# Feed-forward input split from PSUM, squares moved to ScalarE, rope weights padded on the host

## The edit

In the feed-forwards ScalarE scales each chunk of the turned input from PSUM with its gain and rounds it in one activation (`high_norm`), and VectorE takes the same PSUM chunk, multiplies and subtracts in one instruction (`low_norm`). At the end VectorE only adds, and ScalarE sums the squares of each half (`ffn_residual`, and the loop at the end of ScalarE's `ffn`). WPAD comes whole from a host array (a new input, zeros and the 32 columns) through the sync queue into the third region of SLOT[3], ahead of w_uv. For the second attention VectorE makes XT2, and ScalarE then XT, from the same banks; TensorE's first product there waits for XT2 alone. The names ending in R are aliases of buffers and no instruction uses them.

```diff
@@ -144,19 +144,25 @@
         arena_at = -(-nc.sbuf_base // 32) * 32
         AR = sb("AR", [P, 18200])
 
+        def twin(name, shape):
+
+            at = -(-nc.sbuf_base // 32) * 32
+            x = sb(name, shape)
+            return x, nc.alloc_sbuf_tensor_at(name + "_R", shape, F32R, offset=at)
+
         ARH = nc.alloc_sbuf_tensor_at("ARH", [P, 17408], F32R, offset=arena_at)
         ps = ctx.enter_context(nc.psum_tensor("ps", [P, 8, 512], F32))
         CT = sb("CT", [P, NCONST])
-        SLOT = [sb(f"SLOT{s}", [P, 4096]) for s in range(4)]
+        SLOT, SLOTR = zip(*(twin(f"SLOT{s}", [P, 4096]) for s in range(4)))
         H = sb("H", [P, NT, D])
         XS = sb("XS", [P, NT, D])
-        XT = sb("XT", [P, KC, S])
-        XT2 = sb("XT2", [P, KC, S])
+        XT, XTR = twin("XT", [P, KC, S])
+        XT2, XT2R = twin("XT2", [P, KC, S])
         V = sb("V", [P, NT, D])
-        OT = sb("OT", [P, KC, S])
+        OT, OTR = twin("OT", [P, KC, S])
         ROWG = sb("ROWG", [P, D])
         GCOL = sb("GCOL", [P, P])
-        WF = sb("WF", [P, KC, 16])
+        WF, WFR = twin("WF", [P, KC, 16])
         SS = sb("SS", [P, 16])
         RS = sb("RS", [P, 16])
         BF = sb("BF", [P, 16])
@@ -199,7 +205,7 @@
         QRAW = arena(9056, 2, S)
         COS = arena(9568, 2, S)
         SIN = arena(10080, 2, S)
-        WPAD = arena(10592, KC, 96)
+        WPAD = view(SLOT[3][:, 2 * D:2 * D + KC * 96], KC, 96)
         KVA = arena(11360, NT, 768)
         CKT = arena(12896, 2, S)
         CQT = arena(13408, 6, S)
@@ -395,7 +401,7 @@
             sp.dma_start(POSI[0:96, :], a["positions"].to_broadcast([96, S])).then_inc(sem("pos_here"), 16)
             fill(1, (slot(1, 4, QR), w_dq[:, 0:4, :]))
             fill(2, (slot(2, 4, QR), w_dq[:, 4:8, :]))
-            fill(3, (slot(3, 2, D), w_uv))
+            fill(3, (WPAD, rows(a["w_krope"], 0, 96)), (slot(3, 2, D), w_uv))
             qk(rows(w_uq, 0, 192), w_uk[:, :, 0:P])
             with T.loop("mla", PAIRS - 1) as i:
                 qk(dyn(w_uq, i * 192 + 192, 192), w_uk[:, :, ds(i * P + P, P)])
@@ -504,7 +510,7 @@
                     m.then_inc(full["v"][b], 1)
                     T.add(free["v"][b])
 
-            def turned(src, n_chunks, banks=(0, 1, 2, 3)):
+            def turned(src, n_chunks, banks=(0, 1, 2, 3), reader="v", freer="v"):
 
                 pe.wait_ge(sem("xs_ready"), T.next(sem("xs_ready")))
                 for g in range(n_chunks // 2):
@@ -515,11 +521,11 @@
                         m = pe.matmul(ps[:, b, n_ * P:(n_ + 1) * P], src[:, n_ % 2, k * P:(k + 1) * P], DG[:, n_ % 2, :], start=True, stop=True)
                         if n_ < 3:
                             first(m)
-                    m.then_inc(full["v"][b], 1)
-                    T.add(free["v"][b])
-
-            def norm_t():
-                turned(H, KC)
+                    m.then_inc(full[reader][b], 1)
+                    T.add(free[freer][b])
+
+            def norm_t(reader="v"):
+                turned(H, KC, reader=reader)
                 evacuated(0, 1, 2, 3)
 
             def cols(X, t, k):
@@ -619,7 +625,7 @@
                 return [(l(0), r(0)), (l(0), r(1)), (l(1), r(0))]
 
             def ffn(l):
-                norm_t()
+                norm_t("a")
                 evacuated(0, 1, 2, 3)
                 flush()
                 pe.wait_ge(sem("xh_ready"), T.next(sem("xh_ready")))
@@ -729,8 +735,9 @@
 
             ffn(0)
 
-            norm_t()
-            pe.wait_ge(sem("wpad_here"), T.next(sem("wpad_here"), 17))
+            turned(H, KC, freer="a")
+            pe.wait_ge(here[3], T.next(here[3], 32))
+            pe.wait_ge(sem("norm_low"), T.next(sem("norm_low"), 4))
             take(4)
             group(ps[0:96, 4, 0:S], ((WPAD[:, k, :], XT2[:, k, :]) for k in range(KC))).then_inc(full["a"][4], 1)
             T.add(free["a"][4])
@@ -743,6 +750,7 @@
 
             pe.wait_ge(here[1], T.next(here[1], 16))
             pe.wait_ge(here[2], T.next(here[2], 16))
+            evacuated(2, 3)
             for t in range(NT):
                 for c in range(2):
                     b = (2, 3, 6, 7)[2 * t + c]
@@ -758,7 +766,6 @@
             T.add(free["v"][5])
             turned(KVA, 2)
             evacuated(0)
-            pe.wait_ge(here[3], T.next(here[3], 16))
             for c in range(2):
                 for t in range(NT):
                     b = (4, 5)[t]
@@ -1307,13 +1314,19 @@
                 act.wait_ge(full["a"][4 + b], T.next(full["a"][4 + b]))
                 act.activation(SG[:, b, :], ps[:, 4 + b, 0:S], ACT.Silu).then_inc(sem("silu_ready"), 1)
 
+            def high_norm(dst, name):
+
+                for g in range(4):
+                    act.wait_ge(full["a"][g], T.next(full["a"][g]))
+                    for k in (2 * g, 2 * g + 1):
+                        m = act.activation(dst[:, k, :], ps[:, g, k % 2 * S:k % 2 * S + S], ACT.Copy, scale=gcol(name, k, 1))
+                    m.then_inc(sem("norm_high"), 1)
+
             def ffn(l):
                 for b in range(2):
                     high_gu(b)
                 root()
-                for g in range(4):
-                    act.wait_ge(sem("xt_ready"), T.next(sem("xt_ready")))
-                    act.copy(XH[:, 0, 2 * g:2 * g + 2, :], XT[:, 2 * g:2 * g + 2, :]).then_inc(sem("high_ready"), 1)
+                high_norm(XH[:, 0], f"ffn{l}")
                 for b in range(2):
                     high_dn(b)
                 with T.loop(f"ffn{l}", FB // 2 - 1) as i:
@@ -1324,6 +1337,12 @@
                         high_dn(b)
                 for b in range(2):
                     gated(b)
+                for c in range(2):
+                    for t in range(NT):
+                        act.wait_ge(sem("grown"), T.next(sem("grown")))
+                        m = act.activation(XS[:, t, c * 512:(c + 1) * 512], H[:, t, c * 512:(c + 1) * 512], ACT.Square,
+                                           accum_out=SS[:, 10 + NT * c + t:11 + NT * c + t])
+                m.then_inc(sem("squared"), 1)
 
             root()
             act.wait_ge(sem("ident_here"), T.next(sem("ident_here"), 16))
@@ -1362,8 +1381,11 @@
 
             root()
 
-            act.wait_ge(sem("wpad_here"), 1)
-            act.dma_start(WPAD[:, :, 64:96], rows(a["w_kv_a"], 256, 288)).then_inc(sem("wpad_here"), 16)
+            for g in range(4):
+                act.wait_ge(sem("norm_low"), T.next(sem("norm_low")))
+                for k in (2 * g, 2 * g + 1):
+                    m = act.activation(XT[:, k, :], ps[:, g, k % 2 * S:k % 2 * S + S], ACT.Copy, scale=gcol("attn1", k, 1))
+                m.then_inc(free["a"][g], 1)
             act.wait_ge(sem("angle_ready"), T.next(sem("angle_ready")))
             act.activation(COS[0:96, 0, :], ANG[0:96, 0, :], ACT.Sin)
             act.activation(SIN[0:96, 0, :], ANG[0:96, 1, :], ACT.Sin).then_inc(sem("sin_ready"), 1)
@@ -1671,6 +1693,19 @@
                         dve.tensor_copy(V[:, t, c * 512:(c + 1) * 512], ps[:, b, :]).then_inc(free["v"][b], 1)
                         T.add(free["v"][b])
 
+            def ffn_residual():
+
+                for c in range(2):
+                    for t in range(NT):
+                        b = 2 * t + c
+                        dve.wait_ge(full["v"][b], T.next(full["v"][b]))
+                        half = H[:, t, c * 512:(c + 1) * 512]
+                        TT(half, half, ps[:, b, :], ALU.add).then_inc(free["v"][b], 1)
+                        T.add(free["v"][b])
+                        settled(b)
+                        signal("grown")
+                dve.wait_ge(sem("squared"), T.next(sem("squared")))
+
             def residual(banks_of=lambda c, t: 2 * c + t, order=None):
                 for c in range(2):
                     for t in range(NT):
@@ -1728,6 +1763,18 @@
                 low(HT[:, b, 1, :], SG[:, b, :], HT[:, b, 0, :]).then_inc(free["v"][4 + b], 1)
                 T.add(free["v"][4 + b])
 
+            def low_norm(dst, high, name):
+
+                for g in range(4):
+                    dve.wait_ge(sem("norm_high"), T.next(sem("norm_high")))
+                    for k in (2 * g, 2 * g + 1):
+                        m = STT(dst[:, k, :], ps[:, g, k % 2 * S:k % 2 * S + S], gcol(name, k, 1), high[:, k, :].bitcast(F32), ALU.mult, ALU.subtract)
+                    m.then_inc(free["v"][g], 1)
+                    T.add(free["v"][g])
+                    settled(g)
+                spare.append(34 + len(spare) % 24)
+                return dve.tensor_copy(SM[:, spare[-1]:spare[-1] + 1], SM[:, 33:34])
+
             def first_gu():
 
                 dve.wait_ge(sem("high_ready"), T.next(sem("high_ready"), 2))
@@ -1736,16 +1783,7 @@
 
             def ffn(l):
                 scaled(H, D, squared=True).then_inc(sem("xs_ready"), 1)
-                for g in range(4):
-                    dve.wait_ge(full["v"][g], T.next(full["v"][g]))
```

(20 more changed lines are left out.)

## What the kernel has to compute

```python
def rmsnorm(x, g):
    xf = x.astype(jnp.float32)
    inv = lax.rsqrt(jnp.mean(xf * xf, axis=-1, keepdims=True) + RMS_EPS)
    return (xf * inv).astype(x.dtype) * g

def mla_shared_kv(h, positions, kv_norm, w_kv_a, ckv_norm, w_uk, w_uv):
    hn = rmsnorm(h, kv_norm)
    a = hn @ w_kv_a                                   # 1024 x (256 + 32)
    c_kv = rmsnorm(a[..., :KV_RANK], ckv_norm)
    k_rope = rope(a[..., KV_RANK:][:, :, None, :], positions)
    ...

def swiglu(xn, w_gate, w_up, w_down):                 # 1024 -> 2816 -> 1024
    return (jax.nn.silu(xn @ w_gate) * (xn @ w_up)) @ w_down

def first_block(...):
    h = x
    for l in range(2):
        if l == 1:
            k_shared, v_shared = mla_shared_kv(h, ...)
        xn = rmsnorm(h, attn_norm[l])
        h = h + (fox_attention if l == 0 else mla_attention)(xn, ...)
        h = h + swiglu(rmsnorm(h, ffn_norm[l]), w_gate[l], w_up[l], w_down[l])
    return rmsnorm(h, final_norm)
```

## Baseline

| what | value |
|---|---|
| time, median of 3 runs | 1963.29 us (1955.23 to 1964.63) |
| profiled execution | 1963.11 us, span 1961.3 us |
| mean granted TensorE clock | 0.949 |
| busy: TensorE, VectorE, ScalarE | 1734.0, 1019.6, 510.2 us |
| chain that ended last: PE, DMA, DVE, issue | 72%, 16%, 7%, 3% |
| first feed-forward, TensorE's products | 191.97 to 380.47 us |
| second feed-forward, first product | 596.78 us |
| ScalarE cast of 128x512 (L1316) | 0.62 us each |
| VectorE square of 128x512 (L1683), 20 in the span | 0.69 us each |
| w_uv issued, on landing | 365.9 us, 11.0 us later |

### Its profile

How to read it: one execution, slowest core, us unless ns; L and a number is a source line. 1 busy time by engine, 2 the same in 40 slices (tenths; PEclk the granted TensorE clock), 3 DMA queues, 4 the chain that set the end, 5 groups by cost and what they waited for, 6 DMA issues and landing times.

```text
span 1961.3 us, 22190 instructions
## 1 busy us (share of the span) xinstructions
PE 1734.0 (88%) x7497; PEld 1181.4 (60%) x7497; DVE 1019.6 (52%) x2438; ACT 510.2 (26%) x1012; POOL 279.1 (14%) x264
## 2 busy tenths in 40 slices
PE   7998999889989999799999899968878889788876
PEld 4784999856648999587565468543434434344332
DVE  1234555533435554445734311377776667776765
ACT  1342444212324443143211001122222212222222
POOL 0000000000000000000000000045434343333540
PEclk8999999999998999899999999989989999898998
DMA  5253566501336565133322325099999999999996
GB/s 173 77 169 103 167 192 183 167 16 44 96 103 181 180 184 182 31 126 124 105 110 80 115 78 189 25 371 420 420 421 421 422 421 421 421 421 421 422 421 255
DMA packets 209713, 435.30 MB, mean 222 GB/s; under 512 B 11649, under 2 KB 145153, under 8 KB 175745
## 3 DMA queue, kind: packets, MB, share of 16 engines
q0 software_dynamic: 36864, 268.45, 33.0%
q1 hardware_dynamic: 171760, 166.06, 26.5%
q10 hardware_dynamic: 1040, 0.13, 0.0%
HBM read 433.53 MB, written 1.05 MB: 222 GB/s over the span
## 4 chain that ended last, share of the span: by engine, by line
PE 72%; DMA 16%; DVE 7%; issue 3%; ACT 1%; POOL 0%; DVEq 0%; SPq 0%; POOLq 0%; ACTq 0%
PE ps L484 40%; DMA OT<-in_peer_uv,IX 15%; PE ps L1220 11%; PE ps L645 6%; PE ps L925 3%; PE ps L938 2%; PE ps L515 2%; PE ps L549 1%; PE ps L490 1%; PE ps L1135 1%; DVE SLOT L2277 1%; PE ps L1017 1%; DVE AR L1992 1%; PE ps L556 1%; DMA XT<-in_w_pq_by_head 0%
## 5 line engine op out<-in xcount | busy, mean ns | idle before, releaser
L1595 POOL DMA_INDIRECT SLOT<-in_peer_uv,IX x128 | 136.1, 1064 | 1520.2 <-DVE IX L2271 1276.0
L1220 PE MATMUL ps<-SLOT,AR 128*128 128x512 f32 x512 | 263.8, 671 | 96.6 <-ACT AR L1549 96.6
L484 PE MATMUL ps<-ARH 128*128 128x256 f32 x2112 | 261.0, 286 | 7.6 <-DVE ARH L1710 7.6
L484 PEld LDWEIGHTS ps<-ARH 128*128 128x128 f32 x2112 | 260.2, 195 | 9.5 <-issue 7.9
L1220 PEld LDWEIGHTS ps<-SLOT,AR 128*128 128x128 f32 x512 | 108.1, 216 | 245.9 <-issue 129.6
L2277 DVE SCALAR_TENSOR_TENSOR SLOT<-SLOT,V 128x1024 f32<-128x1024 f32 x128 | 153.3, 1224 | 77.4 <-DMA SLOT<-in_peer_uv,IX 75.4
L484 PE MATMUL ps<-XT,SLOT 128*128 128x256 f32 x832 | 183.2, 380 | 2.2 <-DVE XT L1659 1.3
L1710 DVE TENSOR_TENSOR ARH<-SLOT,ARH 128x2048 fp32r<-128x2048 f32 (+1 forms) x88 | 154.1, 1756 | 49.3 <-ACT ARH L1298 32.5
L484 PEld LDWEIGHTS ps<-XT,SLOT 128*128 128x128 f32 x832 | 157.4, 190 | 25.2 <-issue 3.7
L1220 PE MATMUL ps<-AR 128*128 128x512 f32 x320 | 144.6, 601 | 12.1 <-ACT AR L1549 12.1
L484 PE MATMUL ps<-SLOT,XT 128*128 128x512 f32 (+3 forms) x384 | 148.5, 547 | 4.0 <-DVE XT L1659 2.6
(11 more groups left out here) (338 smaller groups left out, 2119.4 us busy)
## 6 DMA issues: line engine op xcount, KB each, us to landing
SLOT<-in_w_gate SPq DMA_DIRECT2D x44, 512.0 KB, 4.0
SLOT<-in_w_up SPq DMA_DIRECT2D x44, 512.0 KB, 5.3
SLOT<-in_w_down SPq DMA_DIRECT2D x44, 512.0 KB, 5.2
SLOT<-in_w_in SPq DMA_DIRECT2D x9, 2048.0 KB, 8.6
SLOT<-in_fox_w_in SPq DMA_DIRECT2D x16, 512.0 KB, 3.9
XT<-in_w_pq_by_head SPq DMA_DIRECT2D x8, 1024.0 KB
SLOT<-in_mla_w_uq SPq DMA_DIRECT2D x8, 576.0 KB
SLOT<-in_fox_w_in SPq DMA_DIRECT2D x2, 2048.0 KB, 13.2
```

The source lines that it names most:

```text
L484: m = pe.matmul(outp, l, r, start=(n_ == 0), stop=(n_ == len(pairs) - 1))
L1220: m = pe.matmul(ps[:, 2 * t + c, :], DIAG[:, j, :], v_row(j)[:, c * 512:(c + 1) * 512], start=False, stop=False)
L1595: pool.indirect_dma_start(PAIR[j], None, pairs, bass.IndirectOffsetOnAxis(IX[:, t, j:j + 1], 0)).then_inc(gathered[j], 16)
```

## Expected

TensorE bounds the feed-forward loops, and the change acts on its idle times around them: 3.1 + 0.6 + 1.1 + 1.0 = 5.8 us, plus 1 us for the clock, gave likeliest 1956.5 us, range 1950 to 1963.

## On the chip

Run time stayed within half a per cent, down by 0.49%.

| | before | changed |
|---|---|---|
| median, 22 runs each | 1956.21 us | 1948.76 us |
| lowest to highest | 1947.71 to 1965.21 us | 1944.14 to 1955.52 us |
| profiled execution; span | 1963.11; 1961.3 us | 1949.66; 1947.9 us |
| mean granted TensorE clock of it | 0.949 | 0.954 |

The ratio is 0.9951, with a 95% interval of 0.9939 to 0.9964: 0.49% faster, 9.6 us of 1956.21 (7.0 to 11.9 us); the medians are 7.45 us apart. Before's median stood at 1963.29 us over the first 3 runs and at 1956.21 us over 22.

A forecast was written before the change was run, and what follows sets the result against it.

The forecast's parts named there:

- The level: Whole kernel: likeliest 1956.5 us, range 1950 to 1963; faster by over 0.5%: 0.20, within: 0.76, slower: 0.04.
- Feed-forward input: Start of both feed-forwards: splitting bank by bank from PSUM lets TensorE start 1.6 us earlier, twice, 3.1 us in all.
- Feed-forward tails: End of both feed-forwards: 1.0 us won by moving squares off VectorE, 0.7 us lost to Sqrt's table load; net 0.3 each.
- the root's table load: Feed-forward tails: Sqrt's load of 1.28 us, so far hidden, comes behind the last square against 0.57 us of VectorE work.
- The memset: Behind the first feed-forward, at 384.14: the memset and its signal go, 1.1 us, once.
- Second attention's input: Second attention: only one of two products per bank stays on VectorE and TensorE waits for no more, about 1.0 us.
- The padded weights: Second attention: they land behind weights that were there 17 us ahead of the first product, so cost nothing.
- The clock: TensorE's clock, granted at 0.64 behind the idle time, may fall less behind a shorter one: 1 us added.
- The strongest way to the other side: Copies, semaphore passes and table load outweigh squares saved, ScalarE and VectorE collide, clock no better: about 1966 us; slower: 0.04.

## Looking back

### Why the prediction was right in its waits and wrong in its level

The main cause of the gain is that TensorE waits less, above all ahead of each feed-forward's first product, where the wait counts twice: as time, and by the clock behind it. With the feed-forward input's split from PSUM alone the kernel had a ratio of 0.9940 to before; with the same split and 1.2 us of waiting put back, 1.0015. What share of the whole change this part has is less sure: in the traces it is 5.4 us of 8.2, but with everything except the split the kernel still took 6.5 us less than before, and the split brought 4.0 us more (means of 1960.1, 1953.6 and 1949.6 us). The forecast was 1956.5 us, 6.8 us below 1963.29, in a range of 1950 to 1963; measured were 1948.76 us, 7.45 us below a median of before that had come down to 1956.21, and 9.6 us (7.0 to 11.9) by the ratio.

- **The level.** The prediction took the 1963.29 us of three runs as before's level and hung a range 13 us wide on it. That step failed and alone moved the measured time out of the range. Over 22 runs before spans 1947.7 to 1965.2 us with a median of 1956.21, in two groups (12 runs up to 1956.51 us, 10 from 1960.62 us), and two of the first three runs and the profiled execution it read, 1963.11 us, were of the upper one. The forecast 6.8 us below the later level would be 1949.4 us. That this is so near 1948.76 us is in part luck: the waits were forecast too large and the clock's share too small.
- **Feed-forward input, forecast 1.6 us earlier each, 3.1 in all.** The mechanism is right and the size is off: TensorE's wait fell from 3.79 to 2.56 us, 1.2 us each, 2.4 in all. The prediction put 2.15 us behind the last bank's arrival: 0.75 for two chunks of ScalarE, priced at 0.38 us each by an activation without a gain column, and 0.8 for VectorE's two. The pairs took 0.85 and 0.89 us, and VectorE, at 0.91 us a bank, still had the bank before in work and began the last one some 0.1 us later than ScalarE's pair alone would have let it (an estimate from the same rows). The Trainium skill, "ScalarE: Activation LUTs", What ACT_TABLE_LOAD costs, gives an activation with one pointer operand 280 ns and 0.833 ns an element, and 93 ns of overlap, by which two of 256 would take 0.89 us (an estimate from that page); this trace has 0.85 us for the pair.
- **Feed-forward tails, forecast 0.3 us each.** Right to 0.1 us. In the second one, from VectorE's first addition to the root, 6.08 us became 5.87. The four squares of 0.69 us on VectorE overlapped partly with TensorE's last banks, and the root's table load, once hidden at 375.44, stood open with 1.28 us behind the last square, as forecast.
- **The memset, forecast 1.1 us.** VectorE no longer clears the padded weights. From first addition to the turning 7.83 us became 6.64, so 1.2 us for tail and memset together where 1.4 were forecast.
- **Second attention's input, forecast 1.0 us.** One of the two products a bank went from VectorE to ScalarE, and TensorE doesn't wait for it. TensorE's wait behind the turning fell from 2.20 to 0.83 us, 1.4 us. The padded weights cost nothing: they landed 9.9 us after their issue and TensorE's bracket there names no transfer.
- **The clock, forecast 1 us.** This term was too small. The prediction named the turning behind the first feed-forward as the place; there the clock stayed low (0.64 before, 0.63 after), behind 4.6 us of idle time that remained. It rose where the prediction didn't look: a feed-forward's first 96 products took 13.22 to 13.24 us, once 14.30, in all eight cases traced behind 3.8 us of idle time, and 11.74 or 11.75 us in five of the six behind 2.56 us (13.00 in the sixth). That is 1.5 us each, 3.0 in all where both are short. That the idle time ahead is the reason was shown by filling it, in the kernel before, with products of zeros: the same 96 products then took 11.51 and 11.52 us, the turning 3.84 us, and the whole kernel 0.9 to 9.2 us less than before, though its waits got no shorter.

Waits of 2.4 + 1.2 + 0.2 + 1.4 = 5.2 us and 3.0 us of clock make 8.2 us, inside the 7.0 to 11.9 us of the ratio. The forecast of the sum, 6.8 us, was a little below it. The strongest way to the other side (the copies, the table load and collisions cost more than the squares saved, about 1966 us) did not come: ScalarE's eight chunks took 3.52 us, 0.44 each, and the clock fell less often than before.

What stays open: the parts do not add up. The split alone had 7.4 to 16.1 us, all but the split 5.1 to 11.6 us, and both together 7.0 to 11.9 us over 22 runs; and putting the wait back cost at least 7 us where the traces show 5.4 us. Later stages differ between executions of one kernel by as much, and one or two traces of each kernel don't tell whether the shorter waits also shift those.

### What to carry to other kernels

A wait ahead of a dense run of products on TensorE may cost more than its length: here 1.2 us of waiting carried 1.5 us of slower products behind it. Look at the duration of the first products behind each gap against the same products later (13.23 against 11.51 us) before pricing a gap. And before a range is hung on a median of three, look at the spread: two executions of one and the same kernel differed by 9 us. Here 22 runs of each kernel told a change of some 9 us to within 2.5 us. One stage read from the trace shows much smaller steps, such as a wait of 2.56 us in place of 3.79, but not what the whole kernel gains.

### What the runs showed of the hardware

- The granted clock of TensorE goes with most of the spread of one kernel: over 23 runs of the kernel before, time and mean granted clock (0.949 to 0.957) correlate with -0.81, and 0.001 of clock goes with 1.2 us. The Trainium skill, "TensorE: Matmul & The Clock Gate", What's actually happening, says that the same kernel may see another number of slow products from run to run; the trace agrees, with 13.00 and 11.74 us for one pass of the changed kernel behind the same 2.56 us of idle time.
- Products of zeros keep the clock up: the turning behind the first feed-forward took 3.84 us at 1.00 with 26 of them (52 rows of the trace) ahead of it, and 5.94 and 6.06 us at 0.62 and 0.64 in the two traces of the kernel before, without them.
- Square needed no table load of its own between Silu and Sqrt; only the load for the root appears, 1.28 us, and it began when the last square had been read out (375.89 us), though ScalarE had stood idle for 3.95 us ahead of the first square.
